# Five matmuls a block instead of six in the all-token stages, and short projection tiles placed between long ones

## The chip, the cores and the metric

The kernel runs on all 8 NeuronCores of one Trainium2 chip. The metric is the device time in microseconds of the slowest core. The names of the engines in the profile: PE is TensorE's matmul, PEld its weight load, DVE is VectorE, ACT is ScalarE, POOL is GpSimd, SP is SyncE, which issues the transfers.

## What is computed

The reference is a two-layer model over 16 meta tokens and 512 tokens of width 1024. Each layer has a half-weighted SwiGLU block, a mixer and a second SwiGLU block. Layer 0's mixer is a sum of differential attention (4 heads) and a low-rank attention (MLA, 4 heads); layer 1's is a sliding-window attention.

```python
for l in range(DEPTH):
    h = h + 0.5 * swiglu(rms_norm(h, ffn1_norm[l]), ffn1_w_gate[l], ffn1_w_up[l], ffn1_w_down[l])
    hn = rms_norm(h, mix_norm[l])
    h = h + (ab_mixer(hn, ...) if l % 2 == 0 else swa_mixer(hn, ...))
    h = h + 0.5 * swiglu(rms_norm(h, ffn2_norm[l]), ffn2_w_gate[l], ffn2_w_up[l], ffn2_w_down[l])
return rms_norm(h, final_norm)[:, BLOCK:]

def ab_mixer(h, w_in, ...):
    q_a, k_a, v_a, c_q, c_kv, k_r = jnp.split(h @ w_in, list(AB_SPLITS), axis=-1)
    o_a = diff_attention(partial_rope(q_a), partial_rope(k_a), v_a, lam, k_valid)
    q_b = rms_norm(c_q, q_norm) @ w_uq      # 256 -> 4 heads x (128 + 64)
    kv = rms_norm(c_kv, kv_norm) @ w_ukv    # 256 -> 4 heads x (128 + 128)
    o_b = mla_attention(q_b[nope], rope(q_b[rope]), kv[nope], rope(k_r), kv[v], k_valid)
    return jnp.concatenate([rms_norm(o_a, subln) * (1.0 - lambda_init), o_b], axis=-1) @ w_out
```

## The kernel before, in words

**Work split.** Every core computes the first SwiGLU block and the keys and values of layer 0 for all 528 tokens ("all-token" stages), because its queries need them; from the queries of layer 0 on it computes only the 208 tokens it needs ("near"), and in the last stages its own 64. Activations lie with features on the 128 partitions and tokens along the free axis.

**Products in three parts.** Weights and activations are fp32 and go through TensorE as fp32r. Each is split into a high part (fp32r) and a low part (what is left), and a product is hi·hi + hi·lo + lo·hi: for a weight block of 128 x 128, `wh` times the activations' high and low part and `wl` times their high part. `all_tokens` (line 664) does this for 528 tokens as six matmuls of 264 columns, into the two banks of a PSUM pair; `near_tokens` (line 674) as one matmul of 416 columns (208 high, 208 low) at line 678 and one of 208 at line 680. In the near form the product with the low part has columns of its own and is added on the way out; in the all-token form all three parts accumulate in the same columns.

**Stages.** `plan` (line 122) lists them: gate/up of 22 tiles and down of 8 tiles, each twice (all tokens); `proj`, the projections of layer 0's mixer; `attention`; its output projection; then four near gate/up and down pairs, the window attention and the core's own rows. A tile is one output block of 128 features. In gate/up and in the long projections (from `xg`, the normalised input) it runs over 8 weight blocks, in down over 11, in the short projections (from the low-rank `low_ckv`, `low_cq`) over 2.

**Weights.** A unit is 1024 columns of weights, 512 KB (128 KB for a short tile). SP loads units in order into raw slots (`load`, line 596; the transfer is issued at line 620), ten up to the first attention's end. `Splits` sets the order of the work on them: after tile *n*, ScalarE makes the high part of the unit four further on (`split_hi`, line 1143), VectorE the low part (`split_lo`, line 1439), into four `w_hi` and four `w_lo` slots. A raw slot is free when its low part is done.

**PSUM and hand-overs.** Tiles take turns on two pairs of banks; tile *n* + 2 waits for the eviction of tile *n* (`tile_free`, semaphore `tile_out`). Every engine runs its instructions in the order written out for it. In all-token gate/up VectorE takes the gate tile out of PSUM with the norm's factor (line 1537), ScalarE applies Silu, VectorE takes the up tile (1555), multiplies (1558) and makes the low part of the product (1561). The very first pair is taken raw (`first_pair`, lines 1495 and 1510), since the norm's factor comes later; between, VectorE adds up the squares (lines 1489 to 1507). Down tiles are added to `h` at line 1577.

**Projections.** `projections` on each engine goes through the tile list: two `ckv`, two `cq` (near), `kr`, then for each of four heads a long key tile `dk`, value tile `dv` and near query tile `dq`, and at the end 14 short tiles in the order r0 v0 k0 v1 r1 k1 v2 q0 k2 v3 q1 k3 q2 q3 (v, k: values and keys of MLA, all tokens; r, q: its queries, near). Rotations and transposes of a tile are jobs of their own, which TensorE does inside a later tile (`auxiliary`), followed by three or four VectorE operations (rotation) or two ScalarE copies (transpose). The short tiles' results share SBUF with `xg`, so they stand after the last long tile. The first scores (line 863) wait for all rotations.

## Time and profile before

| | us |
|---|---|
| median of 3 runs | 1055.09 (1054.74 to 1128.96) |
| the profiled execution | 1055.2 |
| its span, slowest core (core 4) | 1053.4 |
| spans of the 8 cores | 1034.5 to 1053.4 |

The span is the time from the first to the last instruction on one core; the rest of an execution lies around it. Busy time of TensorE counts each matmul's record from its start to its modelled end; records overlap, so the pace is read from starts, or from a stretch of time and the number of matmuls in it. PEclk is the granted TensorE clock as a share of 2.4 GHz. Idle time of an engine is put down to what released it; "issue" means that the profile shows nothing that it waited for.

### The profile page before, as it was taken

How to read it: one execution, taken by the hardware profiler on the slowest of the kernel's cores; microseconds unless marked ns; L12 is line 12 of the kernel's file. 1: busy time of each engine (PE TensorE's matmuls, PEld its weight loads, DVE VectorE, ACT ScalarE, POOL GpSimd, SP SyncE). 2: the span in 40 equal slices, each digit the busy share in tenths (PEclk: the TensorE clock that was granted, in tenths of full speed). 3: DMA queues.
4: the chain of work that ended last, by engine and by line, in shares of the span. 5: the costliest groups of instructions: out<-in, count | busy, mean ns of one | idle time of the engine just before them, and what ended most of it. 6: DMA issues, size and time to landing. Idle time of an engine off the chain costs nothing.

```text
span 1053.4 us, 17870 instructions; the slowest of 8 cores (1034.5 to 1053.4 us)
## 1 busy us (share of the span) xinstructions
PE 1013.7 (96%) x7350; PEld 940.3 (89%) x7350; DVE 604.4 (57%) x914; ACT 419.7 (40%) x735; POOL 151.9 (14%) x159
## 2 busy tenths in 40 slices
PE   4999999999999999999899999999999999997998
PEld 4999999999999999999767799999999999974652
DVE  4644442344444556455775689779789879863000
ACT  5322232132323223122454466556666556643110
POOL 0000000000000222100001144224334324320000
PEclk9999999999999999999999999999999999998887
DMA  8732323323232322100701299767667678889980
GB/s 266 252 101 82 99 81 97 100 85 100 82 101 81 101 81 89 47 26 26 205 1 40 81 296 336 248 219 222 201 217 234 219 210 265 304 252 339 318 309 10
DMA packets 48833, 169.17 MB, mean 161 GB/s; under 512 B 5488, under 2 KB 7792, under 8 KB 48624
## 3 DMA queue, kind: packets, MB, share of 16 engines
q1 hardware_dynamic: 48608, 167.90, 50.5%
q8 instruction: 58, 0.95, 0.4%
q14 instruction: 23, 0.19, 0.1%
q10 hardware_dynamic: 144, 0.13, 0.0%
HBM read 167.75 MB, written 0.26 MB: 159 GB/s over the span
## 4 chain that ended last, share of the span: by engine, by line
PE 83%; issue 8%; DVE 6%; DMA 1%; ACT 1%; POOL 0%; SPq 0%; POOLq 0%; DVEq 0%; ACTq 0%
PE tile L670 43%; PE tile L678 21%; PE tile L680 10%; DVE w_lo L1439 2%; PE tile L954 2%; PE aux L895 2%; DMA h<-x_t 1%; DVE xg_near L1453 1%; PE tile L863 1%; PE aux L688 1%; PE aux L883 1%; PE aux L702 1%; DVE neg_max L1688 0%; DVE h L1573 0%; PE aux L814 0%
## 5 line engine op out<-in xcount | busy, mean ns | idle before, releaser
L670 PE MATMUL tile<-xg,w_hi 128*128 128x264 f32 x1760 | 289.4, 287 | 14.9 <-DVE xg L1453 13.0
L1143 ACT ACTIVATE w_hi<-raw 128x1024 fp32r<-128x1024 f32 (+1 forms) x167 | 167.0, 1003 | 326.7 <-PE tile L670 303.8
L670 PEld LDWEIGHTS tile<-xg,w_hi 128*128 128x128 f32 x1760 | 245.6, 190 | 15.8 <-issue 12.7
L1439 DVE TENSOR_TENSOR w_lo<-raw,w_hi 128x1024 fp32r<-128x1024 f32 (+1 forms) x167 | 199.5, 1195 | 33.8 <-ACT w_hi L1143 30.8
L678 PE MATMUL tile<-xg_near,w_hi 128*128 128x416 f32 x720 | 217.4, 367 | 1.3 <-DVE xg_near L1453 1.3
L680 PE MATMUL tile<-xg_near,w_lo 128*128 128x208 f32 x720 | 185.9, 258 | 0.0
L670 PE MATMUL tile<-xg,w_lo 128*128 128x264 f32 x880 | 178.1, 284 | 0.0
L678 PEld LDWEIGHTS tile<-xg_near,w_hi 128*128 128x128 f32 x720 | 134.9, 187 | 2.9 <-DVE xg_near L1453 2.0
L680 PEld LDWEIGHTS tile<-xg_near,w_lo 128*128 128x128 f32 x720 | 137.2, 191 | 0.0
L670 PEld LDWEIGHTS tile<-xg,w_lo 128*128 128x128 f32 x880 | 136.6, 189 | 0.0
L670 PE MATMUL tile<-act_all,w_hi 128*128 128x264 f32 x704 | 113.8, 283 | 0.0
L678 PE MATMUL tile<-act_near,w_hi 128*128 128x416 f32 x352 | 105.8, 367 | 0.0
L1439 DVE TENSOR_TENSOR w_lo<-raw_more,w_hi 128x1024 fp32r<-128x1024 f32 x72 | 96.6, 1342 | 8.0 <-ACT w_hi L1143 5.8
L670 PEld LDWEIGHTS tile<-act_all,w_hi 128*128 128x128 f32 x704 | 97.0, 188 | 0.0
L680 PE MATMUL tile<-act_near,w_lo 128*128 128x208 f32 x352 | 90.6, 257 | 0.0
L1143 ACT ACTIVATE w_hi<-raw_more 128x1024 fp32r<-128x1024 f32 x72 | 75.5, 1054 | 15.3 <-PE tile L680 15.2
L670 PE MATMUL tile<-act_all,w_lo 128*128 128x264 f32 x352 | 70.8, 282 | 0.0
L1985 POOL TENSOR_TENSOR act_near<-pn,act_near 128x208 fp32r<-128x208 f32 x44 | 60.1, 1366 | 68.4 <-ACT act_near L1164 68.4
L680 PEld LDWEIGHTS tile<-act_near,w_lo 128*128 128x128 f32 x352 | 67.1, 191 | 0.0
L678 PEld LDWEIGHTS tile<-act_near,w_hi 128*128 128x128 f32 x352 | 66.0, 187 | 0.4
L670 PEld LDWEIGHTS tile<-act_all,w_lo 128*128 128x128 f32 x352 | 54.2, 188 | 0.0
L1555 DVE TENSOR_TENSOR row<-tile,rbc 128x528 f32<-128x528 f32 x21 | 14.9, 708 | 68.2 <-PE tile L670 68.2
(278 smaller groups left out, 1114.6 us busy)
## 6 DMA issues: line engine op xcount, KB each, us to landing
raw<-w_gu SPq DMA_DIRECT2D x94, 512.0 KB, 4.5
raw_more<-w_gu SPq DMA_DIRECT2D x61, 512.0 KB, 5.6
raw<-w_dn SPq DMA_DIRECT2D x44, 512.0 KB, 3.9
raw_more<-w_dn SPq DMA_DIRECT2D x34, 512.0 KB, 5.0
raw<-w_ab SPq DMA_DIRECT2D x17, 512.0 KB, 3.5
raw<-w_abo SPq DMA_DIRECT2D x8, 512.0 KB, 5.4
raw_late<-w_gu SPq DMA_DIRECT2D x8, 512.0 KB, 10.0
raw_late<-w_dn SPq DMA_DIRECT2D x8, 512.0 KB, 18.8
```

The lines of the kernel that those rows point to most:

```text
L670: mm = pe.matmul(pair[:, bank, 0:HALF_T], wt, x[:, part, bank * HALF_T:(bank + 1) * HALF_T], start=start and n == 0, stop=stop and n == 2)
L678: pe.matmul(ps[:, 0:2 * NEAR].rearrange("p (c n) -> p c n", c=2), wh, x[:, :, 0:NEAR], start=start, stop=False)
L680: return pe.matmul(ps[:, 0:NEAR], wl, x[:, 0, 0:NEAR], start=False, stop=stop)
L688: mm = pe.matmul(aux_ps[a % 2][0:width, 0, j:j + 1], r[:, t0:t0 + width], ones[:, 0:1], start=i == 0, stop=i == len(rows_in) - 1)
L702: mm = pe.matmul(aux_ps[a % 2][:, bank, col:col + width], rstd[0:width, j:j + 1].to_broadcast([width, P]), ident[0:width, 0:width], start= ...
L863: pe.matmul(cols, dq[hd][c][:, q0:q0 + nq], dk[hd][:, ks], start=True, stop=True)
L895: mm = pe.matmul(value_ps, v[0:n, j, vs], pt[hd % 2][0:n, j, :], start=j == 0, stop=j == len(KEY_TILES) - 1)
L954: mm = pe.matmul(ps[64 * half:64 * half + OWN, 0:n].rearrange("p (a b) -> p a b", a=moving.shape[1]), stationary, moving, start=start, sto ...
L1143: act.activation(hi, raw, ACT.Copy).then_inc(hi_ready, 1)
L1439: dve.tensor_tensor(lo, raw, hi, ALU.subtract).then_inc(lo_ready, 1)
L1555: dve.tensor_tensor(as_wide(u_buf), wide(up), as_wide(rbc), ALU.mult).then_inc(tile_out, 1)
L1985: pool.tensor_tensor(act_near[:, i, 1, :], pn[:, :], act_near[:, i, 0, :], ALU.subtract).then_inc(act_lo_ready, 1)
```

## The change

Per weight block of an all-token stage there are now five matmuls. The tokens are cut at 256: for the first 256, one matmul of 512 columns writes hi·hi to the first half of bank 0 and hi·lo to the second half; the other 272 tokens keep the old form in bank 1. So each all-token tile needs a joining step: ScalarE copies hi·lo out of PSUM into `first_lo` (`take_first`), VectorE adds hi·hi to it, into the second half of bank 0 (`join`), and then the 528 columns lie side by side for the old eviction (`joined_wide`). Down tiles do without the copy: VectorE adds hi·hi to `h` in an operation of its own. Short projection tiles keep six matmuls (`all_tokens_short`).

The short tiles are moved between the long ones, and first scores wait only for the rotations of their own head. As `xg` is then still in use, the short tiles' results get an SBUF region of their own, cut out of the raw slots: four raw slots stay, and six (`RAW_HELD`) are free only after the first attention.

```diff
+FIRST_T = 256
-RAW_A = 10
+RAW_A, RAW_HELD = 4, 6
-RAW_MORE = RAW_XG_REGION + RAW_ACT_REGION
+RAW_MORE = RAW_HELD + RAW_XG_REGION + RAW_ACT_REGION
...
+            if kind in ("gu", "proj") and not t.near and t.k == KD:
+                at["joined"] += 1
+                t.joined = at["joined"]
...
-    for hd in range(DH):
-        tiles += [Tile("rope_p", "dk", hd, ab(5 + 3 * hd + 1)), Tile("value", "dv", hd, ab(5 + 3 * hd + 2)),
-                  Tile("rope_p", "dq", hd, ab(5 + 3 * hd), near=True)]
...
-    tiles += [short[name[0]](int(name[1])) for name in "r0 v0 k0 v1 r1 k1 v2 q0 k2 v3 q1 k3 q2 q3".split()]
+    tiles += [short[name[0]](int(name[1])) for name in
+              "K0 V0 Q0 v0 K1 r0 k0 V1 v1 Q1 r1 k1 K2 v2 q0 V2 k2 Q2 v3 q1 K3 k3 V3 Q3 q2 q3".split()]
...
+        def joined_wide(ps):
+
+            flat = ps.rearrange("p b n -> p (b n)")
+            return flat[:, 512 - FIRST_T:512 - FIRST_T + T].rearrange("p (c n) -> p c n", c=2)
...
             def all_tokens(pair, u, blk, x, start, stop):
+                rest = pair[:, 1, 0:T - FIRST_T]
+                pe.matmul(pair[:, 0, :].rearrange("p (c n) -> p c n", c=2), wh, x[:, :, 0:FIRST_T],
+                          start=start, stop=False)
+                pe.matmul(rest, wh, x[:, 0, FIRST_T:T], start=start, stop=False)
+                pe.matmul(rest, wh, x[:, 1, FIRST_T:T], start=False, stop=False)
+                pe.matmul(pair[:, 0, 0:FIRST_T], wl, x[:, 0, 0:FIRST_T], start=False, stop=stop)
+                return pe.matmul(rest, wl, x[:, 0, FIRST_T:T], start=False, stop=stop)
...
+                if it["kind"] == "diff" and it["qb"] == 0:
+                    pe.wait_ge(placed, max(t.placed for t in proj.tiles if t.dst in ("dk", "dq") and t.index == it["hd"]))
+                if it["kind"] == "mla" and it["hd"] == 0 and it["qb"] == 0:
                     pe.wait_ge(placed, proj.placed)
+                    pe.wait_ge(tile_out, proj.tiles[-1].o + 1)
...
+            def take_first(t):
+                act.wait_ge(used, t.done_at)
+                if t.joined > 1:
+                    act.wait_ge(first_joined, t.joined - 1)
+                act.activation(first_lo[:, :], tiles_ps[t.pair][:, 0, FIRST_T:2 * FIRST_T], ACT.Copy
+                               ).then_inc(first_taken, 1)
...
+                    else:
+                        take_first(g)
                     splits.upto(g.last_unit)
...
                         if st.stats and st.norm == 0 and i == 0:
+                            take_first(u)
                             act.wait_ge(first_scaled, 1)
...
+            def join(t):
+                dve.wait_ge(first_taken, t.joined)
+                ps = tiles_ps[t.pair]
+                dve.tensor_tensor(ps[:, 0, FIRST_T:2 * FIRST_T], ps[:, 0, 0:FIRST_T], first_lo[:, :], ALU.add
+                                  ).then_inc(first_joined, 1)
+                dve.wait_ge(first_joined, t.joined)
...
                 full(g)
-                dve.tensor_copy(as_wide(g_buf), wide(tiles_ps[g.pair])).then_inc(tile_out, 1)
+                join(g)
+                dve.tensor_copy(as_wide(g_buf), joined_wide(tiles_ps[g.pair])).then_inc(tile_out, 1)
...
+                        first_h = h[:, 0, d, 0:FIRST_T]
+                        step(dve.scalar_tensor_tensor(out=first_h, in0=ps[:, 0, 0:FIRST_T], scalar=st.scale,
+                                                      in1=first_h, op0=ALU.mult, op1=ALU.add))
+                        dve.scalar_tensor_tensor(out=row_h, in0=joined_wide(ps), scalar=st.scale,
```

## Rows read from the trace of the kernel before

**Rows 1.** The page: span, and busy time of each engine.
```profile
span 1053.4 us, 17870 instructions; the slowest of 8 cores (1034.5 to 1053.4 us)
...
PE 1013.7 (96%) x7350; PEld 940.3 (89%) x7350; DVE 604.4 (57%) x914; ACT 419.7 (40%) x735; POOL 151.9 (14%) x159
```

**Rows 2.** Windows: stretch, its length, busy time of each engine, granted clock, DMA.
```profile
43.40:408.20 364.80, 364.80 (x3026) 364.80 (x3026) 163.12 (x186) 100.19 (x116) 16.68 (x8) 1.00 0.31 95
408.20:522.20 114.00, 109.28 (x841) 106.79 (x839) 66.76 (x120) 33.56 (x64) 6.77 (x16) 0.99 0.26 77
...
938.00:1053.00 115.00, 103.23 (x611) 52.27 (x610) 19.18 (x54) 20.57 (x60) 4.04 (x6) 0.82 0.76 250
```

**Rows 3.** Chain that ended last, in order of time: start, length, what.
```profile
22.47 9.68 PE tile L670 x78
...
35.68 1.35 PE aux L702 x12
...
43.40 364.87 PE tile L670 x3024
```

**Rows 4.** Groups by form, TensorE: count, busy us, mean ns of one.
```profile
L678 PE MATMUL tile<-xg_near,w_hi 128*128 128x416 f32 x720 | 217.4, 367 | 1.3 <-DVE xg_near L1453 1.3
...
L680 PE MATMUL tile<-xg_near,w_lo 128*128 128x208 f32 x720 | 185.9, 258 | 0.0
L670 PE MATMUL tile<-xg,w_lo 128*128 128x264 f32 x880 | 178.1, 284 | 0.0
...
L670 PE MATMUL tile<-act_all,w_lo 128*128 128x264 f32 x352 | 70.8, 282 | 0.0
```

**Rows 5.** Timeline, TensorE, where near matmuls follow all-token ones: start, length.
```profile
416.58 0.35 PE L678 MATMUL tile<-xg,w_hi 128*128 128x416 f32 x1
416.77 0.26 PE L680 MATMUL tile<-xg,w_lo 128*128 128x208 f32 x1
416.87 0.36 PE L678 MATMUL tile<-xg,w_hi 128*128 128x416 f32 x1
417.07 0.26 PE L680 MATMUL tile<-xg,w_lo 128*128 128x208 f32 x1
```

**Rows 6.** Groups by form, evictions out of PSUM on VectorE and ScalarE.
```profile
L1532 DVE TENSOR_TENSOR ga<-tile,gl 128x208 f32<-128x208 f32 x44 | 16.0, 363 | 5.3 <-ACT gl L1158 5.3
...
L1158 ACT ACTIVATE gl<-tile 128x208 f32<-128x208 f32 x45 | 15.4, 343 | 46.9 <-PE tile L680 46.9
...
L1555 DVE TENSOR_TENSOR row<-tile,rbc 128x528 f32<-128x528 f32 x21 | 14.9, 708 | 68.2 <-PE tile L670 68.2
```

**Rows 7.** Timeline of the start, ScalarE and VectorE.
```profile
22.33 0.70 DVE L1495 COPY row<-tile 128x528 f32<-128x528 f32 x1
22.95 2.06 DVE L1489 TENSOR_TENSOR first_square<-first_square,first_square 128x528 f32<-128x528 f32 x3
24.26 1.99 ACT L1143 ACTIVATE w_hi<-raw 128x1024 fp32r<-128x1024 f32 x2
25.34 1.23 DVE L1439 TENSOR_TENSOR w_lo<-raw,w_hi 128x1024 fp32r<-128x1024 f32 x1 [0.33 <-ACT w_hi L1143]
...
32.27 1.06 ACT L1143 ACTIVATE w_hi<-raw 128x1024 fp32r<-128x1024 f32 x1 [6.02 <-DMA raw<-w_gu]
...
42.56 0.70 DVE L1537 TENSOR_TENSOR row<-tile,rbc 128x528 f32<-128x528 f32 x1
```

**Rows 8.** Timeline, TensorE among the short tiles; in brackets the wait before.
```profile
507.02 0.73 PE L670 MATMUL tile<-low_ckv,w_hi 128*128 128x264 f32 x4 [1.48 <-issue]
...
522.26 0.68 PE L863 MATMUL tile<-dk,dq 128*128 128x264 f32 x2 [1.47 <-DVE mqn L1598]
```

**Rows 9.** Loads after attention: two timeline rows, and the page's time to landing.
```profile
607.35 8.20 SPq L620 DMA_DIRECT2D raw_more<-w_gu  x12
...
619.12 2.00 ACT L1143 ACTIVATE w_hi<-raw 128x1024 fp32r<-128x1024 f32 x2
...
raw_more<-w_gu SPq DMA_DIRECT2D x61, 512.0 KB, 5.6
```

More of the change, by code:

```diff
@@ L124, in plan @@
     stages, units, used_at = [], [], []
-    at = dict(o=0, a=0, r=0, f=0, low=0, part=0, used=0)
+    at = dict(o=0, a=0, r=0, f=0, low=0, part=0, used=0, joined=0)
     def add(kind, tiles, order=None, packed=None, **more):
@@ L250, in plan @@
         t.near_n, t.near_before = n, near[n - 2].o if n >= 2 else None
-    st.placed = sum(t.kind.startswith("rope") for t in tiles)
+    st.placed = 0
+    for t in tiles:
+        if t.kind.startswith("rope"):
+            st.placed += 1
+            t.placed = st.placed
     items = []
@@ L421, in build @@
         raw_slots = [place(f"raw{i}", [P, UNIT], F32) for i in range(RAW_A)]
+        c = [cursor[0]]
+        mqn = [place(f"mqn{i}", [P, NEAR], F32, c) for i in range(MH - 1)]
+        mqr = [place(f"mqr{i}", [P, NEAR], F32, c) for i in range(MH)]
+        mkn = [place(f"mkn{i}", [P, T], F32, c) for i in range(MH)]
+        mv = place("mv", [P, 5, MH * P], F32, c)
+        end_held = c[0]
+        raw_slots += [place(f"raw_held{i}", [P, UNIT], F32) for i in range(RAW_HELD)]
+        assert end_held <= cursor[0]
         raw_slots += raw_more
@@ L1188, in gate_up @@
                         act.activation(s_buf[:, :], g_buf[:, :], ACT.Silu).then_inc(silu_ready, 1)
+                        if not (st.stats and st.norm == 0 and i == 0):
+                            take_first(u)
                     splits.upto(u.last_unit)
@@ L1509, in first_pair @@
                 full(u)
-                dve.tensor_copy(as_wide(u_buf), wide(tiles_ps[u.pair])).then_inc(tile_out, 1)
+                join(u)
+                dve.tensor_copy(as_wide(u_buf), joined_wide(tiles_ps[u.pair])).then_inc(tile_out, 1)
                 splits.upto(g.last_unit + 3 - W_SLOTS)
@@ L1664, in projections @@
                         full(t)
-                        dve.tensor_tensor(dst.rearrange("p (c n) -> p c n", c=2), wide(tiles_ps[t.pair]), as_wide(r),
+                        if t.joined:
+                            join(t)
+                        dve.tensor_tensor(dst.rearrange("p (c n) -> p c n", c=2),
+                                          (joined_wide if t.joined else wide)(tiles_ps[t.pair]), as_wide(r),
                                           ALU.mult).then_inc(tile_out, 1)
@@ L1997, in _ @@
                                 rstd_of(j["a"], NEAR if of.near else T)
-                    pool.wait_ge(used, [t for t in st.tiles if t.src == "x"][-1].done_at)
                     zeros_beside([mqr[0:2], mqr[2:4]])
```

27 lines of the change are left out of this document (18 added, 9 removed).

## The prediction

> **What bounds the kernel now.** I read the page's busy line first, then the stages in the table of windows, then the chain of waits, then single instructions. The busy line [rows 1] shows TensorE matmul busy for 96% of the span and every matmul with a weight load of its own (7350 of each). The windows [rows 2] split this up: in the all-token gate/up and down stages (43.4 to 408.2) TensorE is busy for the whole 364.8 us at granted clock 1.00, that is 2.4 GHz, while VectorE works for 163 us and ScalarE for 100 us of them; in the projection stage (408.2 to 522.2) it is busy for 109.28 of 114.0 us. The chain [rows 3] says the same of the first stretch in one line: 3024 matmuls of L670 in 364.87 us, 120.66 ns each, no other engine in between. So the bound of the part that the change touches is the pace of TensorE's instructions, and the question is what a matmul of 264 columns costs beyond its columns. Streamed at 2.4 GHz, 264 columns take 110.0 ns; each matmul takes 10.7 ns more, and a block of six 724 ns.
>
> **The five matmuls.** The columns of a block stay 6 x 264 = 1584: now 512, 272, 272, 256 and 272, or 660 ns at 2.4 GHz. One instruction goes. No row of before has an fp32r matmul of 512 columns, so I price it from the near stages. There a block is one matmul of 416 and one of 208 columns, and the starts [rows 5] come 0.19 or 0.20 us after a 416 and 0.10 us after a 208: 0.30 us for a pair, 260 ns of it columns. Read by starts alone a 416 would cost 173.3 + 31.7 = 205 ns. But the records' own lengths [rows 4] say where the wait lies: from 208 to 264 columns they grow by 26 ns for 56 columns (23 by the clock), from 264 to 416 by 83 ns for 152 columns (63 by the clock). A 416 behind a 208 thus starts some 20 ns before it can stream; the first 416, behind a 264, shows only 0.35 us instead of 0.37 [rows 5]. Moving these 20 ns to the 208 gives 115 to 117 ns for the 208 and 183 to 185 ns for the 416, so 10 to 12 ns beyond the columns for the long one, as for the 264, and a floor near 116 ns for a short one.
>
> With that: 512 costs 213.3 + 10.2 = 223.5 ns, each 272 the 264's 120.66 plus 8 columns, 124.0 ns, and the 256, between the 208 and the 264, 117.5 ns. The block is 223.5 + 372 + 117.5 = 713 ns, 11 ns less than 724. Bounds: if the wide one carries the 31.7 ns that the starts show, the block is 734.5 ns, 10.5 ns more than now; if it carries nothing and the other four stay at 120.66 ns, it is 696 ns, 28 ns less. I take 11 ns, as the lengths of the records are the nearer row.
>
> The blocks are counted from the low-part matmuls, two a block [rows 4]: 880/2 = 440 from xg and 352/2 = 176 from act_all, 616 together. The first four tiles (32 blocks) belong to the start, below. So 584 x 11 ns = 6.4 us less (from 6.1 more to 16.4 less).
>
> By the Trainium skill, TensorE: Matmul & The Clock Gate, section "Back-to-back issue gap", a matmul costs its columns at 2.4 GHz plus about 2.5 ns; by that rule the block would go from 675 to 672.5 ns and the change would save 584 x 2.5 ns = 1.5 us instead of 6.4. The trace does not agree with it for these fp32r matmuls (120.66 ns where the rule has 112.5).
>
> **The join behind each tile.** The cross term of the first 256 tokens now lies in columns of its own, so every all-token tile of gate/up and projections (44 + 11) gets a ScalarE copy of 256 columns and a VectorE addition of 256. From 343 ns for a 208-column copy out of PSUM on ScalarE, and 363 and 708 ns for 208 and 528 columns on VectorE [rows 6], they are about 0.40 and 0.42 us; each of the 16 down tiles gets one more VectorE operation of 0.42 us. That is some 71 x 0.42 = 30 us on VectorE and 55 x 0.40 = 22 us on ScalarE, in stretches where they idle for over half the time [rows 2]. A tile leaves PSUM about 1 us later (copy, addition, two hand-overs). TensorE needs the pair back only after the tile between, 5.7 us, while an eviction now takes 0.7 us [rows 6]; so in the running stages this costs nothing. If the cover were gone it would be 1 us a tile.
>
> **The start.** There the cover is gone, and this is the one place where I see a loss. ScalarE's order is fixed: it splits units 2 and 3 (24.26 to 26.25) before it comes to the gate/up code [rows 7], where the first copy now stands. VectorE has taken the first tile at 22.33 until now; it will stand at the join until the copy is done, 26.25 + 0.4, and queued behind it are three sums of squares (2.06 us) and the low part of unit 2, which TensorE's third tile needs. Stepwise: join to 27.2, copy to 27.95, sums to 29.95, low part of unit 2 to 31.2, where it now ends at 26.57 [rows 7]. TensorE has started tile 1 at 22.47 and goes without a stop through 78 matmuls [rows 3]; it will stop after tile 1 (28.2) until 31.2. The second tile's copy stands behind unit 4's split, which waits for its transfer to 32.27 [rows 7], so done at 33.75, just in time for VectorE at 34.0. Everything that follows is shifted by about 2.9 us: statistics after five blocks at 34.8, spread at 38.4 instead of 35.68 [rows 3]. The third tile's eviction at 42.56 [rows 7], which releases tile 4 at 43.40, gets a join and a copy of its own, 0.5 us more, which is late at once because that chain is VectorE's. Sum: 3.4 to 3.6, I take 3.5 us more, all of it kept, as TensorE is the bound afterwards. It would be nothing only if the third tile did not need unit 2's low part so soon; upwards I allow 5 us, if TensorE's clock also falls for a stretch in the new 3 us hole.
>
> **The projection tiles.** Now eight short all-token and six short near tiles stand at the end, and TensorE waits there for evictions: such holes as 1.48 us before 507.02 and 1.47 us before the first scores at 522.26 [rows 8]; with the smaller ones they make up the 114.0 - 109.28 = 4.7 us of [rows 2], and about 5.9 us when the drains of the matmuls are left out. The new order puts them between long tiles. I went through it tile by tile with the durations above (long 5.7 us, long near 2.4, short 1.45, short near 0.6; eviction 0.71 or 2 x 0.37; long split 1.06 and 1.22; rotation 3 x 0.71 or 4 x 0.37). The long tiles give VectorE time, but new places are tight: a 0.6 us tile behind a long one leaves the next but one waiting for the long one's copy, join and eviction (r0 before k0: 1.2 us; r1 before k1: 0.9), a 1.45 us tile behind a long one leaves about 0.3 us (four times), the transposes of V0 and V3 come 0.25 us early, and the last two tiles and the first scores wait 0.75 and 1.0 us for evictions. That is 5.9 us, as much as goes. I take zero; the bounds are 5.9 us gained and 4 us lost. The scores no longer wait for every rotation, but they still wait for the last tile's eviction, as at 522.26 now.
>
> **Four raw slots.** A unit's load is now issued after the low part of the unit four before, and needed after the tile four before: 20 us later in gate/up, at least 4.7 us later among the projections. At the start the loads for units 5 to 7 leave later, but none before VectorE's late chain. After attention 18 slots come free at once instead of 12, at 607.35 [rows 9]; only the first four near units are loaded before that, where now ten are. The fifth is split at about 619 [rows 9]; an issue takes 8.20/12 = 0.68 us and a load lands 5.6 us later in the median [rows 9], so the fifth lands near 613, and a tile uses one in 2.4 us. So zero; if a few came late, 1 to 3 us. POOL clears the short queries' buffers without its wait for the last long tile, off every path.
>
> **The sum.** It is made against the profiled execution, 1055.2 us (its span of 1053.4 [rows 1] and 1.8 around it; the median of the runs is 1055.09, the same for this purpose): 1055.2 - 6.4 + 3.5 + 0 = 1052.3 us.
>
> **Rivals.**
> - *The wide matmul is dear.* Its place is every block: the 416's starts [rows 5] speak for it (31.7 ns beyond its columns), the records' lengths [rows 4] against. Block 734.5 ns: 584 x 10.5 ns = 6.1 us more, with the start 1064.8 us, slower than before. It decides from a saving under 6 ns a block (3.5 us / 584), where the start is no longer paid for. Chance 0.13.
> - *The cost is per column.* 120.66 ns / 264 is 0.457 ns a column and the near pair 0.48; with the columns unchanged nothing is saved: 1055.2 + 3.5 = 1058.7 us. Against it: the 264 and the 416 have the same surcharge once the 20 ns are moved. Chance 0.14. (By the Trainium skill's rule above, 1057.2 us.)
> - *The short tiles' holes close.* If evictions keep up between long tiles, 5.9 us go: 1046.4 us. For it: VectorE is busy for 67 of 114 us [rows 2]; against: the order within its queue. Chance 0.15.
> - *The start is hidden:* 1048.8 us. Chance 0.08.
> - *The floor, not the columns, binds:* 696 ns a block, 16.4 us less, 1042.3 us. Chance 0.08.
> - *The change does not do what it says to the clock:* fewer gaps or a new hole move a stretch of lower granted clock (0.82 from 938 on [rows 2]); 15 us either way. Chance 0.04.
>
> The forecast keeps 0.38.
>
> **How the numbers follow.** The likeliest case is 1052.3 us; alone it has 1048 to 1057. With the rivals on both sides the range is 1042 to 1064 us, which leaves under 2 in 10 out. Two per cent, about what a measurement of this kernel can tell from no change, is 21 us: only the floor together with closed holes, or the clock, reaches that below (0.03), and a dear wide matmul with a longer start and late loads above (0.04). Within 2%: 0.93.
>
> **What would show it.** In the chain, the long stretch of all-token matmuls: 5 a block and 713 ns (365.0 us for 504 blocks become about 359). In the timeline of the start: VectorE idle up to 26.7, a TensorE hole of 3 us before the third tile, tile 4 at about 46.9 instead of 43.40. In the projections: holes spread between the tiles, with much the same sum, and the first scores behind the last eviction. No split waiting for a transfer near 619. The prediction is wrong if the block takes under 700 or over 724 ns, if the start is not late, or if the projection stage is shorter or longer by over 4 us.

## The result, and the profile after

The changed kernel takes 1065.24 us, the kernel before 1054.56 in the same runs; the ratio is 1.0083, with a 95% interval of 1.0066 to 1.0100. The medians are over all runs and the ratio compares runs in the faster of the chip's two states alone, so it is smaller than that of the medians. The kernel is slower, by 9 us (7 to 11), where 1052.3 us was forecast, 2.9 us less than before; the median lies 1.2 us above the end of the range. The profiled execution of after took 1066.97 us.

The page of after, span and busy line (before: [rows 1]):

```profile
span 1064.7 us, 16878 instructions; the slowest of 8 cores (1045.5 to 1064.7 us)
...
PE 1023.6 (96%) x6734; PEld 920.1 (86%) x6734; DVE 633.0 (59%) x985; ACT 436.5 (41%) x790; POOL 151.3 (14%) x159
```

616 matmuls are gone, as planned, and TensorE is busy for 10 us more. The stages tell where the time went. I took the start of each stage's first matmul on all eight cores, before and after, and the means of them in us. Tiles are counted from 0: tile 4 is the fifth, the first behind the start (the expectations of two runs below call it the fourth tile).

| | before | after | |
|---|---|---|---|
| tile 4 starts at | 41.7 | 45.6 | +3.9 |
| from there to the projections | 358.9 | 362.0 | +3.1 |
| projections to first scores | 119.6 | 122.0 | +2.4 |
| scores to the near stages | 90.8 | 90.9 | +0.1 |
| near gate/up and down | 320.3 | 320.3 | 0.0 |
| what follows | 113.5 | 114.5 | +1.0 |

The windows of after, for the slowest core: stretch, length, busy time of TensorE, granted clock, DMA (before: [rows 2]).

```profile
46.02:408.00 361.98, 361.98 (x2480) 1.00 0.29 92
408.00:530.73 122.73, 116.68 (x802) 0.98 0.26 79
```

2480 matmuls are 496 blocks of five: 361.98 / 496 = 730 ns a block. Before it was six times the 120.66 of [rows 3], 724 ns; forecast were 713. The second row is the projections: 6.05 us without TensorE where [rows 2] has 4.7. The timeline of TensorE within the first stretch has one block from start to start (start, length, line; compare [rows 5] for how starts are read):

```profile
100.10 0.39 PE L691 MATMUL tile<-xg,w_hi 128*128 128x512 f32 x1
100.33 0.29 PE L693 MATMUL tile<-xg,w_hi 128*128 128x272 f32 x1
100.46 0.29 PE L694 MATMUL tile<-xg,w_hi 128*128 128x272 f32 x1
100.58 0.28 PE L695 MATMUL tile<-xg,w_lo 128*128 128x256 f32 x1
100.70 0.29 PE L696 MATMUL tile<-xg,w_lo 128*128 128x272 f32 x1
100.83 0.40 PE L691 MATMUL tile<-xg,w_hi 128*128 128x512 f32 x1
```

The row gives hundredths; the mean over the 3968 blocks of the eight cores is 231.8 ns for the 512, 126.9, 126.1 and 126.5 for the three of 272 and 118.4 for the 256, 730 in sum. None of the five came out below its forecast (223.5, three times 124.0, 117.5).

The start in the timeline, VectorE and ScalarE first, then TensorE (before: [rows 7]; a bracket is the idle time before and its releaser):

```profile
24.23 0.36 ACT L1206 ACTIVATE first_lo<-tile 128x256 f32<-128x256 f32 x1
...
24.69 0.43 DVE L1506 TENSOR_TENSOR tile<-tile,first_lo 128x256 f32<-128x256 f32 x1 [4.21 <-ACT first_lo L1206]
25.16 0.71 DVE L1560 COPY row<-tile 128x528 f32<-128x528 f32 x1
25.79 2.06 DVE L1553 TENSOR_TENSOR first_square<-first_square,first_square 128x528 f32<-128x528 f32 x3
27.76 1.22 DVE L1495 TENSOR_TENSOR w_lo<-raw,w_hi 128x1024 fp32r<-128x1024 f32 x1
...
29.03 0.80 PE L691 MATMUL tile<-xg,w_hi 128*128 128x512 f32 x1 [2.40 <-DVE w_lo L1495]
...
46.02 0.47 PE L691 MATMUL tile<-xg,w_hi 128*128 128x512 f32 x1 [1.02 <-DVE row L1604]
```

VectorE stands 4.21 us at the join for ScalarE's copy, the sums and the low part of unit 2 queue behind it, and TensorE stands 2.40 us before its third tile. That hole has an aftermath, in the windows of TensorE:

```profile
28.80:32.00 3.20, 2.97 (x11) 0.50 0.71 251
32.20:35.00 2.80, 2.80 (x24) 1.00 0.06 22
```

After the hole the granted clock is 0.50, that is 1.2 GHz, through the 3.2 us of the first window: 11 matmuls there, and 24 in the 2.8 us of the second. Six other cores have such a spell too, and before no core has one between 24 and 34 us. Core 2 has the same hole, 2.41 us, and no fall of the clock, so the hole does not always bring it.

### The profile page after: what moved, and what is told of

The parts are those of the page before. It is cut to its first block, busy times and chain, and to the rows that moved or that the text cites. A ratio compares the mean times of both kernels' runs of the same rounds, so it can differ in the third digit from the quotient of the medians.

```text
span 1064.7 us, 16878 instructions; the slowest of 8 cores (1045.5 to 1064.7 us)
## 1 busy us (share of the span) xinstructions
PE 1023.6 (96%) x6734; PEld 920.1 (86%) x6734; DVE 633.0 (59%) x985; ACT 436.5 (41%) x790; POOL 151.3 (14%) x159
## 4 chain that ended last, share of the span: by engine, by line
PE 81%; issue 8%; DVE 7%; ACT 2%; DMA 1%; POOL 0%; SPq 0%; DVEq 0%; POOLq 0%; ACTq 0%
PE tile L712 21%; PE tile L691 13%; PE tile L714 10%; PE tile L693 7%; PE tile L696 7%; PE tile L694 7%; PE tile L695 7%; DVE w_lo L1495 2%; PE tile L994 2%; PE aux L935 2%; DMA h<-x_t 1%; DVE xg_near L1517 1%; PE tile L903 1%; PE tile L704 1%; PE aux L722 1%
## 5 line engine op out<-in xcount | busy, mean ns | idle before, releaser
L691 PE MATMUL tile<-xg,w_hi 128*128 128x512 f32 x440 | 179.1, 407 | 15.2 <-DVE xg L1517 11.3
L1183 ACT ACTIVATE w_hi<-raw 128x1024 fp32r<-128x1024 f32 (+1 forms) x131 | 128.7, 983 | 90.6 <-PE tile L696 72.9
L1495 DVE TENSOR_TENSOR w_lo<-raw,w_hi 128x1024 fp32r<-128x1024 f32 (+1 forms) x131 | 152.5, 1165 | 17.0 <-ACT w_hi L1183 14.9
L693 PE MATMUL tile<-xg,w_hi 128*128 128x272 f32 x440 | 128.9, 293 | 0.0
L696 PE MATMUL tile<-xg,w_lo 128*128 128x272 f32 x440 | 128.5, 292 | 0.0
L694 PE MATMUL tile<-xg,w_hi 128*128 128x272 f32 x440 | 128.2, 291 | 0.0
L695 PE MATMUL tile<-xg,w_lo 128*128 128x256 f32 x440 | 125.1, 284 | 0.0
L1506 DVE TENSOR_TENSOR tile<-tile,first_lo 128x256 f32<-128x256 f32 x55 | 23.8, 433 | 137.0 <-ACT first_lo L1206 136.9
L694 PEld LDWEIGHTS tile<-xg,w_hi 128*128 128x128 f32 x440 | 84.2, 191 | 19.9
L691 PEld LDWEIGHTS tile<-xg,w_hi 128*128 128x128 f32 x440 | 84.9, 193 | 16.6 <-issue 13.0
L1206 ACT ACTIVATE first_lo<-tile 128x256 f32<-128x256 f32 x55 | 21.2, 385 | 174.0 <-PE tile L696 174.0
L693 PEld LDWEIGHTS tile<-xg,w_hi 128*128 128x128 f32 x440 | 84.4, 192 | 0.2
L695 PEld LDWEIGHTS tile<-xg,w_lo 128*128 128x128 f32 x440 | 84.2, 191 | 0.0
L696 PEld LDWEIGHTS tile<-xg,w_lo 128*128 128x128 f32 x440 | 84.0, 191 | 0.0
```

The source lines that it names most:

```text
L691: pe.matmul(pair[:, 0, :].rearrange("p (c n) -> p c n", c=2), wh, x[:, :, 0:FIRST_T], start=start, stop=False)
L693: pe.matmul(rest, wh, x[:, 0, FIRST_T:T], start=start, stop=False)
L694: pe.matmul(rest, wh, x[:, 1, FIRST_T:T], start=False, stop=False)
L695: pe.matmul(pair[:, 0, 0:FIRST_T], wl, x[:, 0, 0:FIRST_T], start=False, stop=stop)
L696: return pe.matmul(rest, wl, x[:, 0, FIRST_T:T], start=False, stop=stop)
L1183: act.activation(hi, raw, ACT.Copy).then_inc(hi_ready, 1)
```

## The experiments

On the chips of the experiments the kernel before takes 1042 us: what follows the near stages takes some 107 us in the runs there, against 113.5 in the table above. Each kernel is compared with runs of before in its own call.

**Six matmuls again, everything else kept.** The blocks go back to six of 264 and the joins with them; tile order, buffers and the four raw slots stay as changed.

```diff
-            if kind in ("gu", "proj") and not t.near and t.k == KD:
-                at["joined"] += 1
-                t.joined = at["joined"]
...
-                tokens = near_tokens if st.near else all_tokens
+                tokens = near_tokens if st.near else all_tokens_short
```

> Six matmuls of 264 columns in all all-token stages and the old eviction (no copy, no join); the new tile order and the four raw slots stay. If the loss lies in the block and the joins, the start is as in the kernel before (tile 4 at about 41 to 43 us), the stretch from there to the projections takes 359 us (724 ns a block), and without joins the projections take 118 to 120 us up to the first scores, at most what they took before: 1052 to 1055 us in all. If the new order itself is what costs, the projections stay at 121 to 123 us and the time is about 1056 us. If the four raw slots cost, a split waits for a transfer somewhere before 620 us.

Measured: ratio to before 0.9983 (0.9947 to 1.0019). The loss is gone. On core 5, tile 4 to the projections and on to the scores:

```profile
43.70:402.60 358.90, 358.90 (x2977) 1.00 0.32 94
402.60:519.40 116.80, 113.61 (x891) 1.00 0.29 82
```

As means over the cores that is 358.9 us again, and 117.7, 1.9 less than before. So the new order and the four raw slots cost nothing; the order even gives 1.9 us when no joins are in it.

**Five matmuls in the old order.** Tile order, buffers, raw slots and waits of the scores are those of before.

```diff
-RAW_A, RAW_HELD = 4, 6
+RAW_A = 10
...
-    tiles += [short[name[0]](int(name[1])) for name in
-              "K0 V0 Q0 v0 K1 r0 k0 V1 v1 Q1 r1 k1 K2 v2 q0 V2 k2 Q2 v3 q1 K3 k3 V3 Q3 q2 q3".split()]
+    tiles += [short[name[0]](int(name[1])) for name in "r0 v0 k0 v1 r1 k1 v2 q0 k2 v3 q1 k3 q2 q3".split()]
```

> Five matmuls and the joins stay; tile order, raw slots, buffers and the scores' wait are those of the kernel before. If block and start carry the loss: start as in the changed kernel (tile 4 at 45 to 47 us), 362 us to the projections, 120.5 to 122 us of projections (88 blocks x 6 ns and a join behind each long tile), about 1062 us. If the order of the tiles carries it: 1056 us or less.

Measured: 1.0080 (1.0067 to 1.0094), all of the loss. Tile 4 starts at 45.5 us (mean), the blocks take 362.0 us, projections to scores 120.7. Together with the first run this puts the loss on the five matmuls and their joins, in whatever order the tiles stand.

**The first pair without ScalarE.** VectorE takes the first gate and up tile alone, by a copy of 528 columns and an addition of 256.

```diff
-                join(g)
-                dve.tensor_copy(as_wide(g_buf), joined_wide(tiles_ps[g.pair])).then_inc(tile_out, 1)
+                step(dve.tensor_copy(as_wide(g_buf), joined_wide(tiles_ps[g.pair])))
+                dve.tensor_tensor(g_buf[:, 0:FIRST_T], g_buf[:, 0:FIRST_T], tiles_ps[g.pair][:, 0, 0:FIRST_T], ALU.add
+                                  ).then_inc(tile_out, 1)
```

> The changed kernel, but VectorE takes the first gate and up tile out of PSUM by itself (copy of 528, then an addition of 256 into the row), so that nothing there waits for ScalarE. If the start is kept to the end as computed: third tile's low part at about 27 instead of 29 to 31 us, no hole of 2.6 us and no fall of the granted clock at 28 us, tile 4 about 3.5 to 4.5 us earlier (42 to 43 us), total 1058 to 1060 us. If the start is absorbed later: no change from 1063 us.

Measured: 1.0062 (1.0006 to 1.0119), too wide an interval to tell 3 us. The timeline tells it, VectorE of this run:

```profile
20.39 0.71 DVE L1563 COPY row<-tile 128x528 f32<-128x528 f32 x1 [0.15 <-PE tile L696]
21.13 0.42 DVE L1564 TENSOR_TENSOR row<-row,tile 128x256 f32<-128x256 f32 x1
...
23.45 1.22 DVE L1497 TENSOR_TENSOR w_lo<-raw,w_hi 128x1024 fp32r<-128x1024 f32 x1
```

VectorE now stands 0.15 us instead of 4.21, the low part of unit 2 starts at 23.45 instead of 27.76, and no core's granted clock falls between 24 and 34 us. Tile 4 starts at 42.3 (mean) instead of 45.6: of the 3.9 us, 3.3 were the join behind ScalarE, lower clock included.

**Ten forms of the block in one run.** Pairs of tiles use different forms, written here as the sequence of matmuls: W is the wide one; A and B are its two halves as matmuls of their own (high times high, high times low, first tokens); R and S the same for the rest; w and r the low weights for first and rest. In the forms of 264 columns a, b and c are high times high, high times low and low times high, and the digit is the bank.

```diff
+FORMS = {(0, 3): (0, "a0 a1 b0 b1 c0 c1"), (0, 4): (0, "a0 a1 b0 b1 c0 c1"),
+         (0, 5): (0, "a0 b0 c0 a1 b1 c1"), (0, 6): (0, "a0 b0 c0 a1 b1 c1"),
+         (0, 7): (256, "A R B S w r"), (0, 8): (256, "A R B S w r"),
+         (0, 9): (256, "A B R S w r"), (0, 10): (256, "A B R S w r"),
+         (2, 2): (256, "W R w S r"), (2, 3): (256, "W R w S r"),
+         (2, 4): (248, "W R S w r"), (2, 5): (248, "W R S w r"),
+         (2, 6): (192, "W R S w r"), (2, 7): (192, "W R S w r"),
+         (2, 8): (128, "W R S w r"), (2, 9): (128, "W R S w r"),
+         (2, 10): (256, "R W S w r")}
```

> One look at the pace: gate/up tiles of the first and third stage use ten forms of the block, all of 1584 columns and the same sums. The six of 264 in the order of banks 0 1 0 1 0 1 is the control, 724 ns. Bank theory (a matmul behind one in the same bank costs some 9 ns more): six of 264 in the order 0 0 0 1 1 1 takes about 760 ns; six of 256 and 272 in the order 0 1 0 1 0 1 takes 724, in 0 0 1 1 0 1 about 742; five in the order 0 1 0 1 1 stay at 730. Wide theory (the 512 alone is dear): both orders of 264 take 724, both sixes of 256 and 272 about 724, and cuts at 248, 192 and 128 come down as the wide one shrinks (480, 384, 256 columns). Surcharge theory (each matmul 12 to 13 ns over its columns, short ones held by a floor near 116 ns): sixes of 256 and 272 at 732 to 735, cut at 248 at 728, cut at 192 and 128 above 730, since a short matmul is held by the floor. Column theory (0.457 to 0.461 ns a column whatever the form): all 724 to 730.

The windows of seven of the forms, every one 32 blocks long but the fourth, which is 24 (length, TensorE busy, granted clock, DMA):

```profile
59.43:82.57 23.14, 23.14 (x194) 1.00 0.33 101
...
105.84:128.90 23.06, 23.06 (x195) 1.00 0.29 91
128.90:152.47 23.57, 23.57 (x195) 1.00 0.28 90
222.44:239.97 17.53, 17.53 (x123) 1.00 0.28 87
239.97:263.11 23.14, 23.14 (x162) 1.00 0.30 91
...
286.42:310.43 24.01, 24.01 (x163) 1.00 0.31 91
310.43:335.31 24.88, 24.88 (x162) 1.00 0.26 85
```

By length over blocks: six of 264 as before 723 ns; A R B S w r 721; A B R S w r 737; the form of the change 730; W R w S r, the same five in another order, 723; W R S w r cut at 192 750 and at 128 778 ns. The three forms not shown took 727 (six of 264, banks 0 0 0 1 1 1), 728 (cut at 248) and 726 ns (R W S w r). So the bank theory falls (it had 760 for 0 0 0 1 1 1), and so does the wide theory (with the wide matmul cut down to 384 and 256 columns the block gets dearer). Two things follow. Five matmuls in their best order cost what six cost: no instruction's worth is saved. And the order within a block is worth 7 ns for the five and 16 for the six.

**What makes the wide one dear, and what the order does.** More forms. A negative number means that A, B and w add up in the same columns, so that no join is needed; U is a plain wide matmul over 512 neighbouring tokens, and h marks one that takes the high part of the activations in place of the low.

```diff
+FORMS = {(0, 3): (-256, "A R B S w r"), (0, 4): (-256, "A R B S w r"),
+         (0, 5): (-256, "A R w r B S"), (0, 6): (-256, "A R w r B S"),
...
+         (2, 2): (256, "U R w S r"), (2, 3): (256, "U R w S r"),
...
+         (2, 6): (-216, "A R B S w r"),
+         (2, 7): (0, "a0 a1 b0h b1h c0 c1"),
```

> One look at the pace of a block in ten more forms, each for two or four tiles of the all-token gate/up stages. Some of them leave out or change part of the products on purpose: the wide matmul of one form reads 512 neighbouring high-part tokens instead of 256 high and 256 low ones, one form takes the high part of the activations three times, one takes the high part of the weights three times; what is timed is the pace alone. Theory 1 (a matmul costs its columns at 2.4 GHz plus some 10 ns between matmuls of 256 to 272 columns, and 18 ns for one of 512 columns, however it reads): six accumulating matmuls cut at 256 and 272 take 720 to 721 ns in either order of weights, cut at 240 and 288 about 722; the five with a plain 512 take 723 (order wide, rest, low weights first, rest low part, rest) and 730 (the order of the change), as with the wide one of two pieces; the repeated operands change nothing (723). Rival 2 (the two pieces of 256 that the wide matmul reads are what costs 8 ns more): the plain 512 takes 223 ns and the two forms 715 and 722. Rival 3 (the gain of the form with a column block of its own came from that block, not from its sizes): 256 and 272 accumulating take 723. Rival 4 (time is by columns alone, 0.457 ns each): cut at 216 and 312 still takes 724; if instead a matmul can't start less than about 116 ns after the one before, that form takes about 768.

Windows of the four rows that decide (32, 32, 32 and 16 blocks):

```profile
58.06:81.12 23.06, 23.06 (x195) 1.00 0.33 107
81.12:104.63 23.51, 23.51 (x195) 1.00 0.31 91
...
239.39:262.57 23.18, 23.18 (x162) 1.00 0.27 91
...
285.78:298.10 12.32, 12.32 (x99) 1.00 0.32 106
```

256 and 272 in turn, accumulating, take 721 ns: their sizes did it and not the columns of their own, so rival 3 falls. The same six with the low weights in the middle take 735, against the expectation; cut at 240 and 288 they take 737, where some 722 were expected, and six of 264 in the order a0 a1 c0 b1 b0 c1 take 739. The plain 512 takes 724 where the wide one of two pieces took 723, and its step is 232 ns: how the wide matmul reads is not what costs, so rival 2 falls (in the order of the change the plain one took 725, between the 722 and the 730 expected). Cut at 216 and 312 the block takes 770, as a floor for short matmuls wants. The form with the high part of the activations three times took 739 where 723 was expected, the one with the high weights three times 723.

**The joins without the wide matmul.** Six matmuls of 256 and 272, the cross term still in columns of its own and every join in place.

```diff
-                pe.matmul(pair[:, 0, :].rearrange("p (c n) -> p c n", c=2), wh, x[:, :, 0:FIRST_T],
-                          start=start, stop=False)
+                pe.matmul(hh, wh, x[:, 0, 0:FIRST_T], start=start, stop=False)
                 pe.matmul(rest, wh, x[:, 0, FIRST_T:T], start=start, stop=False)
+                pe.matmul(hl, wh, x[:, 1, 0:FIRST_T], start=False, stop=False)
```

> The changed kernel with six matmuls a block in the joined tiles (256 and 272 columns in turn; the cross term of the first 256 tokens keeps its own columns), so with every join, the late start, the new order and the four raw slots, but a pace that was 720 ns in the form run. Theory (the joins cost at the start and among the projections, apart from the pace): from the fourth tile to the projections 357.3 us, that is 1.6 us less than with six of 264; fourth tile 3.5 us later than in the kernel before; from the projections to the first scores about 122 us as in the changed kernel, against 117.7 with six matmuls and no joins; in sum about 1046 to 1047 us where the kernel before has 1042. Rival (the projections are longer because of the slower blocks alone): 118 us from projections to scores, and about 1043 us in sum.

Measured: 1.0055 (1.0033 to 1.0077), or 1047.5 us, half a microsecond over the expectation. On core 3, tile 4 to projections and on to the scores:

```profile
46.33:403.70 357.37, 357.37 (x2976) 1.00 0.33 94
403.70:526.20 122.50, 116.57 (x890) 0.99 0.27 80
```

The blocks are faster than before (357.37 us for 496, 720.5 ns) and the kernel still is slower: the joins cost by themselves, at the start and among the projections, where TensorE is without work for 5.93 us. Over the cores this stretch is 121.5 us, where the same order without joins has 117.7 with the old blocks. The rival, 118 us, falls.

**Five in their best order, old tile order, start mended.**

```diff
                 pe.matmul(rest, wh, x[:, 0, FIRST_T:T], start=start, stop=False)
+                pe.matmul(pair[:, 0, 0:FIRST_T], wl, x[:, 0, 0:FIRST_T], start=False, stop=stop)
                 pe.matmul(rest, wh, x[:, 1, FIRST_T:T], start=False, stop=False)
-                pe.matmul(pair[:, 0, 0:FIRST_T], wl, x[:, 0, 0:FIRST_T], start=False, stop=stop)
```

> Five matmuls a block in the order wide, rest, low weights first, rest low part, rest, with the old tile order, buffers and raw slots, and the first pair of tiles taken by VectorE alone. Theory (a block of five in its best order costs what six cost, 723 ns, and the start is only some 0.6 us late): 358.9 us from the fourth tile to the projections, about 120 us from there to the scores, 1043 to 1044 us in sum where the kernel before has 1042, so 0 to 2 us more. Rival (fewer instructions do gain once their order is right and the start is mended): 353 us or less for that stretch and under 1038 us. Second rival (the order matters only in the short runs of two tiles that were looked at): 362 us and about 1047 us.

Measured: 1.0029 (1.0016 to 1.0043), 3 us more than before, 1 more than expected. The blocks take 359.0 us, so the order holds over whole stages and saves 3 us against the change; the start is 0.8 us late, and projections to scores take 121.2, 1.6 more than before: in the old order the joins there cost less than in the new.

**Six matmuls cut at 256 and 272, no join, new tile order.**

```diff
-                    for bank in range(2):
-                        mm = pe.matmul(pair[:, bank, 0:HALF_T], wt, x[:, part, bank * HALF_T:(bank + 1) * HALF_T],
-                                       start=start and n == 0, stop=stop and n == 2)
+                    pe.matmul(first, wt, x[:, part, 0:FIRST_T], start=start and n == 0, stop=stop and n == 2)
+                    mm = pe.matmul(rest, wt, x[:, part, FIRST_T:T], start=start and n == 0, stop=stop and n == 2)
```

> Six accumulating matmuls, cut at 256 and 272 instead of twice 264, no join, the new tile order and four raw slots kept. Theory (what a matmul costs beyond its columns grows a little with its columns, and matmuls of 256 and 272 in turn take 720 ns a block): 357.3 us from the fourth tile to the projections instead of 358.9, about 118 us from there to the scores, and 1.5 to 4 us less than the kernel before, 1038 to 1040.5 us. Rival (the cut makes no difference without the columns of its own): 358.9 us, and the time of six matmuls of 264 with the new order, 1040 to 1042 us.

Measured: 0.9970 (0.9957 to 0.9982), 1039.26 against 1041.77 us. This version is 3 us faster than the kernel before, and so faster than both. The blocks on core 5:

```profile
42.26:399.70 357.44, 357.44 (x2977) 1.00 0.32 94
```

That is 720.6 ns a block without a join, where the run of the joins had 720.5 with every join: in the running stages the joins cost nothing. From the projections to the scores it takes 117.3 us (mean).

**One size at a time.** Blocks of six equal matmuls in the banks by turns, seventeen sizes. Sizes over 264 multiply some tokens twice and smaller ones leave tokens out, so only the pace counts.

```diff
+def same(n):
+    return (0, [(b, w, p, b * (T - n), n, 0) for w, p in ((0, 0), (0, 1), (1, 0)) for b in range(2)])
+SIZES = [512, 480, 448, 416, 384, 352, 320, 304, 288, 272, 264, 256, 240, 224, 208, 192, 128]
```

> One look at the pace of a block of six matmuls of one and the same size, banks in turn, for pairs of tiles in the all-token gate/up stages; the sizes run from 512 down to 128 columns (512, 480, 448, 416, 384, 352, 320, 304, then in the second stage 288, 272, 264, 256, 240, 224, 208, 192, 128). Sizes over 264 multiply tokens twice and smaller ones leave tokens out: only the pace is meant. Theory 1 (at full clock a column costs about 0.4515 ns, not the 0.4167 of 2.4 GHz, and an instruction only about 1.3 ns): 232.5 ns a matmul at 512, 189.1 at 416, 145.8 at 320, 131.3 at 288, 117 at 256, 109.7 at 240 unless a floor comes first. Theory 2, the one of the prediction (columns at 2.4 GHz plus 10.3 ns an instruction): 223.6 at 512, 183.6 at 416, 143.6 at 320, 130.3 at 288, 117 at 256, 110.3 at 240. The floor (a matmul can't start less than about 115 ns after the one before it, because each brings a weight load): then 240, 224, 208, 192 and 128 all show about 115 ns; without it 208 shows 95 and 128 shows 59.

Windows of 84 matmuls each (14 blocks), from start to start: 512, 416, 320, 272, 264, 256, 208 and 128 columns.

```profile
61.59:81.00 19.41, 19.41 (x85) 1.00 0.18 55
...
123.79:139.71 15.92, 15.92 (x86) 1.00 0.20 67
...
174.02:186.34 12.32, 12.32 (x87) 1.00 0.30 85
...
301.60:312.19 10.59, 10.59 (x86) 1.00 0.31 89
313.69:323.81 10.12, 10.12 (x87) 1.00 0.29 84
325.24:335.06 9.82, 9.82 (x86) 1.00 0.32 80
...
357.91:367.29 9.38, 9.38 (x86) 1.00 0.28 76
...
379.31:388.69 9.38, 9.38 (x86) 1.00 0.29 79
```

Over 84 that is 231.1, 189.5, 146.7, 126.1, 120.5, 116.9, 111.7 and 111.7 ns. The prediction's own rule (columns at 2.4 GHz plus 10.3) gives 223.6, 183.6 and 143.6 for the first three; from 256 to 512 columns the time grows by 114.2 ns for 256 columns, 0.446 a column. Theory 1 comes close (232.5, 189.1 and 145.8 for the first three). Below some 240 columns there is a floor, at 111.7 ns and not at the 115 expected.

**One order at a time.** Blocks of six matmuls of 264 in seventeen orders of banks, weights and activations; many leave out products, so only the pace counts.

```diff
+ROWS = [row("010101", "hhhhll", "h0 h1 l0 l1 h0 h1"), row("010101", "hhhhhh", "h0 h1 h0 h1 l0 l1"),
...
+        row("001101", "hhhhll", "h0 l0 h1 l1 h0 h1"), row("001101", "hhhhll", "h0 h1 l0 l1 h0 h1"),
```

> One look at the pace of a block of six matmuls of 264 columns in seventeen orders of banks, weights (high h, low l) and activations (high and low part of either half, h0 h1 l0 l1); many change or leave out products, only the pace is meant. In order: hhhhll with h0 h1 l0 l1 h0 h1 (the kernel before, 723 ns); hhhhhh with h0 h1 h0 h1 l0 l1; hhhhll with the same; hhllhh with h0 h1 l0 l1 h0 h1; hlhlhl; llllll; then hhhhll with six times h0; l0 l1 three times; h0 h1 l0 l1 and the high part of the neighbouring block; l0 l1 h0 h1 and the low part of the neighbouring block; banks 011001 with h0 h1 l1 l0 h0 h1; banks 010101 with h0 l1 l0 h1 h0 h1; banks 001101 with h0 l0 h1 l1 h0 h1 and with h0 h1 l0 l1 h0 h1; banks 010101 with h0 l0 h1 l1 h0 h1; with h0 h1, the low part of the neighbouring block, h0 h1; banks 000111 with h0 h1 l0 l1 h0 h1. Theory 1 (the activations' order decides: high after high again, without the low part between, is dear): the second and third form show 735 to 740, the fourth, fifth and sixth 723, six times h0 740 or more. Theory 2 (the weights' order decides): the second shows 723, the third 735 or more, the fourth and fifth 735 to 740. Theory 3 (the banks' order decides): only the forms with 011001, 001101 and 000111 differ from 723.

84 matmuls each: the order of before, the two of the last line above, which differ in the activations alone.

```profile
59.68:69.80 10.12, 10.12 (x87) 1.00 0.28 84
...
286.87:297.14 10.27, 10.27 (x86) 1.00 0.27 85
298.60:308.73 10.13, 10.13 (x87) 1.00 0.24 80
```

120.5, 122.3 and 120.6 ns. The four orders of weights with h0 h1 l0 l1 h0 h1 all show 120.5 to 120.6, so theory 2 falls. The same activations over banks 001101 do too, and h0 l0 h1 l1 h0 h1 over the old banks 010101 shows 122.1, so theory 3 falls (banks 000111 show 121.0). But h0 h1 h0 h1 l0 l1 shows 120.6 as well, where theory 1 wanted 123, and six times h0 shows 121.7. The forms at 120.5 or 120.6 all go through the activations in the pairs h0 h1 and l0 l1; those that break up these pairs (h0 l0 h1 l1, h0 l1 l0 h1, h0 h1 l1 l0) show 122.1 to 122.4, some 10 ns a block more. That is not the whole of it: l0 l1 three times keeps to pairs and shows 122.3, and h0 h1 three times took 739 ns a block in the run of the shapes, 123 a matmul. A rule that covers all of them I have not found.

**The change without the three terms.** Five in their best order, first pair by VectorE alone, projections with six matmuls and no join; new tile order and four raw slots.

```diff
-            if kind in ("gu", "proj") and not t.near and t.k == KD:
+            if kind == "gu" and not t.near and (stages or t not in tiles[:2]):
```

> The change without the three terms found so far: five matmuls in the order wide, rest, low weights first, rest low part, rest; the first pair of tiles taken by VectorE alone; the projections with six matmuls and no join. The new tile order and the four raw slots stay. Theory (the loss was the order within the block, the join at the start and the joins among the projections, and nothing else): 358.9 us from the fourth tile to the projections, start 0.6 us late, 117.7 us from the projections to the scores, so 1041 to 1042 us where the kernel before has 1042 (ratio 0.998 to 1.001). Rival (the joins of the gate/up stages or the four raw slots cost something yet): 1044 us or more.

Measured: 0.9994 (0.9984 to 1.0004). The windows of core 5, tile 4 to projections and on to the scores:

```profile
42.41:401.40 358.99, 358.99 (x2481) 1.00 0.30 93
401.40:518.20 116.80, 113.66 (x890) 1.00 0.27 83
```

With the three terms out nothing of the loss is left, and the ratio is where the theory had it (0.998 to 1.001). The interval is 1 us either way, so a fourth term of about that size is not ruled out, but none is needed. The blocks take 723.8 ns, with 42 joins in gate/up.

## Why the prediction was wrong

**The step that failed is the price of the block**, in the part on the five matmuls: 713 ns, from the 512 at 223.5, the three 272 at 124.0 and the 256 at 117.5. They measured 231.8, 126.5 on average and 118.4, in sum 730, over the 724 that the prediction named as a sign of being wrong. So 584 blocks did not save 6.4 us but lost some 6.2 ns each, 3.6 us; the term is off by 10 us, and that is nearly all of the miss: 1052.3 + 10.0 = 1062.3, against 1055.09 x 1.0083 = 1063.8. It has two halves.

- *The surcharge goes with the columns.* I held the 264's 10.7 ns beyond its columns for the cost of an instruction, which would be saved with it. The run by sizes shows 231.1 / 512 = 0.451 ns a column for the largest and 120.5 / 264 = 0.456 for the old size. The five sizes, each measured alone, sum to 231.1 + 3 x 126.1 + 116.9 = 726 ns, no less than the old six with 723; the five in their best order took 723. I had weighed this as a rival (chance 0.14: nothing saved) and turned it down by the near pair, where I moved 20 ns from the 416 to the 208 until both showed the same surcharge, by the lengths of records whose ends are modelled. Measured alone they are 189.5 and 111.7: the right amount was 205 - 189.5 = 15.5 ns, and those 4.5 ns made a surcharge that grows look constant. By the Trainium skill, TensorE: Matmul & The Clock Gate, section "Back-to-back issue gap", the isolated gap of a matmul of 512 columns is 215.8 ns (estimate from its formula, 512 / 2.4 + 2.5). The run, with a stream of them, shows 231.1.
- *The order within the block.* W R S w r takes 730 ns, W R w S r 723. No step of the prediction asked for it. It is shown that it costs 7 ns a block; why it does is open.

The rival of the dear wide matmul named 1064.8 us, close to what came, but not by its mechanism: it had the 512 at 245 ns and the others as forecast, and the 512 is 232.

**The start** went the way forecast: VectorE at the join, ScalarE's copy behind its splits, the low part of unit 2 late, the third tile late, and all behind it kept late. 3.5 us were forecast and 3.9 measured on the mean of the cores, but the parts differ. The hole is 2.40 us where 3 was forecast, and the wait before tile 4 is 1.02 us where it was 0.59. The rest is the fall of the clock, which the sum left at nothing and only the bound of 5 us allowed for: on core 5 two blocks start 1.49 and 1.32 us before the next (29.03, 30.52, 31.84) instead of 0.73, some 1.3 us by estimate. So the nearness of 3.5 is in part luck. The run of the first pair gave 3.3 us back.

**The projections** were a step that missed by less: zero forecast, 2.4 us measured, within the bounds. Two terms of opposite sign hid in it. The new order gives 1.9 us (119.6 to 117.7 without joins); the joins cost 4.2 (121.5 against 117.3, both with blocks of some 720 ns), and 88 slower blocks 0.5; that makes 2.8 where 2.4 was measured. Part of the difference is the clock: on some cores of either kernel it falls to 0.50 for 3.4 us in this stretch, which costs 1.5 us there, and on the cores without such a spell the stretch takes 118.4 us before and 121.2 after, 2.8 more. The timeline of TensorE in after, matmuls that had to wait:

```profile
466.62 0.73 PE L704 MATMUL tile<-low_ckv,w_hi 128*128 128x264 f32 x4 [1.25 <-issue]
477.25 0.43 PE L712 MATMUL tile<-xg,w_hi 128*128 128x416 f32 x1 [0.43 <-DVE pre L1738]
482.39 0.73 PE L704 MATMUL tile<-low_ckv,w_hi 128*128 128x264 f32 x4 [0.83 <-issue]
...
502.42 0.43 PE L712 MATMUL tile<-xg,w_hi 128*128 128x416 f32 x1 [0.43 <-DVE pre L1738]
```

These are the places forecast, a tile behind a long one that waits for copy, join and eviction. The near query tiles at 477.25 and 502.42 wait for the eviction of a long tile (L1738), not for a transfer. In the run without the three terms TensorE waits 0.36 and 0.83 us at the first and third of these places, and not at all at the other two, so the third wait is the new order's own. The walk through the tiles had the new holes nearly right, 5.9 us forecast and 6.05 measured. It went wrong in what it set them against: 5.9 us for the old ones, with the drains of the matmuls left out, where the same reading as idle time gives 4.7 [rows 2].

**The joins in gate/up and down, the raw slots, the later loads** cost nothing, as forecast: TensorE is busy for all of the 361.98 us with the joins, the near stages take 320.3 us in both kernels, and the run without the three terms keeps the joins of gate/up and the four raw slots and shows no loss.

## What to carry to other kernels

Fewer, wider matmuls save only what an instruction costs and its columns don't: price a matmul from two sizes measured alone, not from a pair in which a short and a long one alternate. A hand-over added behind a tile is free where another tile covers it, and is paid in full at the start and among short tiles; look there first. Before a block is reshaped, time its matmuls in another order: here that alone was worth 7 ns in 730.

## What the runs showed of the hardware that I had not expected

At full clock an fp32r matmul with its own weight load takes 111.7 ns from 128 to 224 columns and some 0.45 ns a column above, not the 0.417 of 2.4 GHz. At a granted clock of 0.50 the surcharge is gone. After the hole at the start of after, within the window at that clock:

```profile
30.52 0.63 PE L691 MATMUL tile<-xg,w_hi 128*128 128x512 f32 x1
30.95 0.43 PE L693 MATMUL tile<-xg,w_hi 128*128 128x272 f32 x1
31.17 0.43 PE L694 MATMUL tile<-xg,w_hi 128*128 128x272 f32 x1
...
31.84 0.51 PE L691 MATMUL tile<-xg,w_hi 128*128 128x512 f32 x1
```

The step after the 512 is 0.43 us, and 512 / 1.2 is 426.7 ns; after the 272 it is 0.22 to 0.23, and 272 / 1.2 is 226.7. By the Trainium skill, TensorE: Matmul & The Clock Gate, section "LDWEIGHTS (loading the stationary operand)", a weight load of 128 columns takes 106.7 ns (estimate, 128 / 1.2). That is near the floor of 111.7; that the load is the floor was not tried. What holds the full clock to 2.2 columns a nanosecond stays open, as does the effect of the order.
